# A second DMA queue for half of the gate and up weights of 26 experts

## The chip, the cores and the metric

The kernel runs on one core of a Trainium2 chip. The metric is the device time of one execution in microseconds; the time of a kernel is the median of its runs. TensorE is called PE, VectorE DVE, ScalarE ACT, GpSimd POOL; the sync engine (SP) computes nothing and issues most of the transfers. A q behind a name (SPq) stands for the engine's instruction queue.

## What is computed

One block of an encoder for 256 tokens of width 1024, in float32: a mixer (a short convolution and an attention with forget gates), and behind it a mixture of 32 experts, of which each token uses 4. The experts read by far the most bytes:

```python
def expert_block(args):
    xb, e = args
    gu = xb @ w_gate_up[e] + b_gate_up[e]          # (1024, 2048)
    x_glu, x_lin = jnp.split(gu, 2, axis=-1)
    x_glu = jnp.minimum(x_glu, SWIGLU_LIMIT)
    x_lin = jnp.clip(x_lin, -SWIGLU_LIMIT, SWIGLU_LIMIT)
    act = (x_glu * jax.nn.sigmoid(SWIGLU_ALPHA * x_glu)) * (x_lin + 1.0)
    return act @ w_down[e] + b_down[e]             # (1024, 1024)
```

## The kernel before

**Tasks.** After the mixer the kernel runs one task for each expert, 0 to 31, each with up to 64 tokens (more tokens of one expert would go to extra tasks at the end). PE's part of a task, in this order: the gate and up matmuls (L1479: 8 steps over the input width with 4 matmuls each; the bias matmuls, L1488, in the middle), the gathering of the next tokens (L1419), the summing of the last task's output into the result (L1450), the turning of the activations (L1428), the down matmuls (L1507: 8 steps with 2 matmuls each), and in even tasks the turning of a selection matrix (L1437). After task 15 a plan for the extra tasks is worked out. The last two tasks are interleaved: gate and up of 30, gate and up of 31, down of 30, down of 31.

**Places of the weights.** The weights of an expert come in six units of 2 MB, each with 16 KB for every one of 128 partitions: four for gate and up (gu0 to gu3, two steps each) and two for down (down 0 and down 1, four steps each). They go into 10 places in SBUF, in the order of UNITS; unit u takes place u % 10. So gu0 of expert e+2 takes the place of gu2 of expert e, gu1 that of gu3, gu2 and gu3 those of the two downs of e, and down 0 and down 1 those of gu0 and gu1 of expert e+1. PE counts up `gu_freed`, `gu_ready`, `down_freed` and `down_ready` when it has used a unit.

**The sync queue.** All units are issued by SP, in order, in one written-out loop over UNITS (L510; L477 where a unit comes in pieces). Ahead of each it waits until the unit that is in the place has been used (`wait_until_used`), and then issues the transfer, which counts up the semaphore of its place. PE waits for that semaphore ahead of the unit's first matmul.

**ScalarE's part of a task** (function `task` in the block of act): the sigmoid (L810), the copy of the gathered tokens (L797), the copy of the turned activations `act_T` (L814), the rounding of the down result `ys_high` (L818, `round_ys`, waits for `down_ready`), and in even tasks `sum_gates` (L805), two sums that wait for DVE's tile `back` (L1116), which waits for PE's turning at the task's end. Seven bodies of four tasks run in a loop of the hardware (`act.Fori`), then `last_body` with the last four tasks.

The kernel has 28 tasks of `E - TPB` and 4 in `last_body`; E is 32, TPB is 4, GU_UNITS is 4.

Of the kernel before, what the change touches and what calls it, by code (L numbers as in the profile page):

```python
# [36 lines left out]
E = 32  # L37
# [10 lines left out]
TPB = 4  # L48
BODIES = E // TPB
# [6 lines left out]
PLACES = 10  # L56
GU_ROWS, DOWN_ROWS = 2, 4
GU_UNITS, DOWN_UNITS = KD // GU_ROWS, KD // DOWN_ROWS
UNITS = [(e, kind, i) for e in range(E - 2) for kind, n in (("gu", GU_UNITS), ("down", DOWN_UNITS)) for i in range(n)]
UNITS += [(e, kind, i) for kind, n in (("gu", GU_UNITS), ("down", DOWN_UNITS)) for e in (E - 2, E - 1) for i in range(n)]  # L60
MASKED = -1e30
HUGE = 3e38

# [46 lines left out]
def chunks_done(u):  # L110

    return max(c for c in range(NCHUNK) if use_of(c) == u) + 1
# [7 lines left out]
def place_slot(n):  # L120

    return (MIXER_USES + 2 * n) % NSLOT if n < NSLOT // 2 else 2 * n


def unit_index(e, kind, i):

    return UNITS.index((e, kind, i))


def build(nc, x, g_mix, w_in, conv_w, b_f, w_conv_o, w_attn_o, w_out, g_ffn, g_ffn_cols, w_router,  # L130
          b_router, w_gate_up, b_gate_up, w_down, b_down, g_final, out):
    with ExitStack() as ctx:
# [3 lines left out]
        def sem(name):  # L136
            return ctx.enter_context(nc.semaphore(name))
# [143 lines left out]
        down_freed = sem("down_freed")  # L281
# [52 lines left out]
        down_ready = sem("down_ready")  # L334
# [50 lines left out]
        gu_k = w_gate_up.rearrange("e (i p j) n -> e i p (j n)", p=P, j=GU_ROWS)  # L385
        dn_k = w_down.rearrange("e (q p j) n -> e q p (j n)", p=P, j=DOWN_ROWS)

        def in_slot(u, k):

            return ring[:, u % NSLOT, :].rearrange("p (k n) -> p k n", k=k)  # L390

        def place_loaded(n):

            return slot_loaded[place_slot(n)] if n < NSLOT // 2 else late_loaded[n - NSLOT // 2]
# [17 lines left out]
        def pair_of_slots(s):  # L412

            return ring[:, s:s + 2, :].rearrange("p s n -> p (s n)")
# [24 lines left out]
        def spread(vector, n):  # L439

            return vector.rearrange("(a n) -> a n", a=1).broadcast_to([P, n])
# [4 lines left out]
        @block.sync  # L446
        def _(sp):
            for t in range(NT):
                sp.dma_start(x_res[:, t, :], x[0, P * t:P * t + P, :]).then_inc(x_loaded[t], 16)
                if t == 1:  # L450
                    sp.dma_start(g_mix_b[:, :], spread(g_mix, D)).then_inc(gmix_loaded, 16)
            for u in range(MIXER_USES):
                if u == 2:
                    sp.dma_start(w_fl[:, :, :], w_in_k[:, :, FORGET_COL:FORGET_COL + HEADS]).then_inc(small_loaded, 16)
                    sp.dma_start(bf_b[:, :], spread(b_f, HEADS)).then_inc(small_loaded, 16)
                    sp.dma_start(taps[:, :, :], conv_w).then_inc(small_loaded, 16)
                    sp.dma_start(br_b[:, :], spread(b_router, E)).then_inc(small_loaded, 16)
                if u >= NSLOT:
                    sp.wait_ge(low_ready, chunks_done(u - NSLOT))
                sp.dma_start(in_slot(u, 2 if u >= 2 * W_IN_GROUPS else 4), mixer_source(u)).then_inc(slot_loaded[u % NSLOT], 16)  # L460

            def weights(e, kind, i):
                return gu_k[e, i] if kind == "gu" else dn_k[e, i]

            def wait_until_used(e, kind, i):

                if kind == "gu":
                    sp.wait_ge(gu_freed if i < GU_UNITS - 1 else gu_ready, (GU_UNITS - 1) * e + i + 1 if i < GU_UNITS - 1 else e + 1)
                else:
                    sp.wait_ge(down_freed if i == 0 else down_ready, e + 1)  # L470

            def load_pieces(e, i, n, pieces):

                rows = pair_of_slots(place_slot(n)).rearrange("p (j n) -> p j n", j=DOWN_ROWS)
                source = dn_k[e, i].rearrange("p (j n) -> p j n", j=DOWN_ROWS)
                for lo, hi, signal in pieces:
                    sp.dma_start(rows[:, lo:hi, :], source[:, lo:hi, :]).then_inc(signal, 16)  # L477

            for u, (e, kind, i) in enumerate(UNITS):
                n = u % PLACES  # L480
                s = place_slot(n)
                if u < NSLOT // 2:
                    sp.wait_ge(low_ready, max(chunks_done(mixer_uses(s + a)[-1]) for a in range(2)))
                elif u == PLACES - 2:
                    sp.wait_ge(chunk_used, last_chunk(group("ya", 1)) + 1)
                elif u == PLACES - 1:
                    sp.wait_ge(chunk_used, NCHUNK)
                    sp.dma_start(ahead[:, :, :], dn_k[E - 1, 0].rearrange("p (j n) -> p j n", j=DOWN_ROWS)[:, 0:2, :])\
                      .then_inc(ahead_loaded, 16)
                    sp.wait_ge(merged_ready, 4)  # L490
                    sp.wait_ge(squares_summed, 2 * NT * 2)
                    sp.wait_ge(logits_ready, 1)
                elif u == PLACES:
                    sp.wait_ge(first_freed, 1)
                    load_pieces(e, i, n, ((0, 1, pieces_loaded[0]),))
                    sp.wait_ge(first_freed, 2)
                    load_pieces(e, i, n, ((1, 2, pieces_loaded[4]),))
                    wait_until_used(*UNITS[0])
                    load_pieces(e, i, n, ((2, 4, place_loaded(n)),))
                    continue  # L500
                else:
                    wait_until_used(*UNITS[u - PLACES])
                if (e, kind, i) == (E - 2, "down", 1):
                    load_pieces(e, i, n, ((0, 2, place_loaded(n)), (2, 4, pieces_loaded[1])))
                elif (e, kind, i) == (E - 1, "down", 0):
                    load_pieces(e, i, n, ((2, 4, place_loaded(n)),))
                elif (e, kind, i) == (E - 1, "down", 1):
                    load_pieces(e, i, n, ((0, 2, place_loaded(n)), (2, 3, pieces_loaded[2]), (3, 4, pieces_loaded[3])))
                else:
                    sp.dma_start(pair_of_slots(s), weights(e, kind, i)).then_inc(place_loaded(n), 16)  # L510
            sp.wait_ge(plan_ready, 1)
            bodies = sp.value_load(plan_i[0:1, XCOLS:XCOLS + 1], min_val=0, max_val=XBODIES)
            with sp.If(bodies > 0):
                with sp.Fori(0, bodies) as xt:
                    for j in range(TPB):
                        e = sp.value_load(plan_i[0:1, bass.ds(xt * TPB + j, 1)], min_val=0, max_val=E - 1)
                        sp.wait_ge(down_ready, xt * TPB + (E + j))
                        for n in range(GU_UNITS + DOWN_UNITS):
                            source = gu_k[e, n] if n < GU_UNITS else dn_k[e, n - GU_UNITS]
                            at = extra_place(n)  # L520
                            sp.dma_start(pair_of_slots(place_slot(at)), source).then_inc(place_loaded(at), 16)
            sp.wait_ge(gu_ready, bodies * TPB + E)
            sp.dma_start(g_final_b, spread(g_final, D)).then_inc(gfinal_loaded, 16)
            for t in range(NT):
                for half in range(2):
                    cols = slice(512 * half, 512 * half + 512)
                    sp.wait_ge(final_ready, 2 * t + half + 1)
                    sp.dma_start(out[0, P * t:P * t + P, cols], x_res[:, t, cols]).then_inc(out_stored, 16)
            sp.wait_ge(out_stored, 16 * 2 * NT)
# [3 lines left out]
        def _(pool):  # L533
# [25 lines left out]
            all_of(causal[:, :], 0.0)  # L559
            select(causal[:, P:2 * P], ALU.is_ge, MASKED, 0, -1, 1)  # L560
            step(pool.iota(iota_i[:, :], pattern=[[1, CAP + 1]], base=0, channel_multiplier=0))
# [93 lines left out]
        def _(act):  # L655
# [164 lines left out]
            def task(n, pair, parity, b):  # L820

                sigmoid(n)
                copy_gathered(pair + 1, 1 - parity, b)
                copy_act(n)
                round_ys(n, parity, b)
                if b == 0:
                    sum_gates(pair + 1, 1 - parity)
# [16 lines left out]
            def body(it):  # L844
                for j in range(TPB):
                    task(it * TPB + j, it * (TPB // 2) + j // 2, j // 2, j % 2)

            act.wait_ge(wrt_loaded, 16 * 3)
            for half in range(2):
                copy_gathered(0, 0, half, ps[6 + half])  # L850
            sum_gates(0, 0)
            with act.Fori(0, BODIES - 1) as it:
                body(it)
            last_body()
            act.wait_ge(plan_ready, 1)
            bodies = act.value_load(plan_i[0:1, XCOLS:XCOLS + 1], min_val=0, max_val=XBODIES)
# [800 lines left out]
```

## Time and profile before

| | |
|---|---|
| median of 3 runs | 1128.38 us (1127.55 to 1128.48) |
| the profiled execution | 1127.04 us |
| its span | 1125.1 us |
| PE, DVE, ACT busy | 1041.5, 296.6, 228.6 us |
| mean granted clock of TensorE | 0.992 |
| moved by DMA | 437.15 MB, mean 389 GB/s |

The time of an execution holds a little more than its span, which goes from the first to the last instruction. PE's busy time contains gaps between pipelined matmuls, so a high share does not say that PE sets the end.

### The profile page before, as it was taken

What the parts mean: (1) busy time and instruction counts of PE and PEld (TensorE: products, weight loads), DVE (VectorE), ACT (ScalarE), POOL (GpSimd) and SP (SyncE); (2) the same over time, 40 slices, a digit from 0 to 9 for tenths busy, and PEclk for the clock granted to TensorE, in tenths of its full rate; (3) what the DMA queues carried; (4) which work ended last, traced back from release to release, by engine and by line L of the source; (5) the groups of instructions that cost most, each with busy time, mean ns of one, the idle gap of its engine ahead of it and who ended that gap; (6) DMA issues with size and microseconds to landing.
All of it is one profiled execution on the core that took longest, in us unless ns stands there. A gap on an engine that the chain in (4) does not pass through costs nothing.

```text
span 1125.1 us, 13427 instructions
## 1 busy us (share of the span) xinstructions
PE 1041.5 (93%) x5698; PEld 518.9 (46%) x5698; DVE 296.6 (26%) x617; ACT 228.6 (20%) x528; POOL 73.4 (7%) x106
## 2 busy tenths in 40 slices
PE   8999999999999999998898889999988888989896
PEld 7988997443333333333333333443333333333332
DVE  5467666412121211212111021212111112121212
ACT  5456554311111111111111101111101111111112
POOL 3043732000000000000000000000000000000000
PEclk9999999999999999999999979999999999999999
DMA  9983545999999999999999999999999999999995
GB/s 331 387 314 113 215 163 207 355 418 428 427 427 428 428 428 428 428 428 428 428 428 428 428 428 428 428 428 428 428 428 428 428 428 427 428 428 428 427 426 211
DMA packets 44378, 437.15 MB, mean 389 GB/s; under 512 B 5408, under 2 KB 5408, under 8 KB 19488
## 3 DMA queue, kind: packets, MB, share of 16 engines
q1 hardware_dynamic: 43872, 435.23, 92.9%
q0 software_dynamic: 448, 1.06, 0.3%
q8 instruction: 47, 0.77, 0.3%
q14 instruction: 11, 0.09, 0.0%
HBM read 435.23 MB, written 1.05 MB: 388 GB/s over the span
## 4 chain that ended last, share of the span: by engine, by line
PE 57%; DMA 34%; DVE 3%; ACT 3%; issue 1%; POOL 1%; DVEq 0%; ACTq 0%; POOLq 0%
DMA ring<-in_w_gate_up 31%; PE ps L1479 20%; PE ps L1507 15%; PE ps L1260 9%; PE ps L1419 4%; DMA ring<-in_w_down 4%; PE ps L1450 2%; PE ps L1252 2%; PE ps L1428 1%; ACT act_T L814 1%; DVE w_low L895 1%; PE ps L1608 1%; ACT p_sb L775 1%; PE ps L1488 1%; DVE p_sb L1003 0%
## 5 line engine op out<-in xcount | busy, mean ns | idle before, releaser
L1479 PE MATMUL ps<-ring,xsT 128*64 128x512 f32 x2048 | 460.9, 597 | 44.4 <-DMA ring<-in_w_gate_up 41.5
L1479 PEld LDWEIGHTS ps<-ring,xsT 128*64 128x64 f32 x2048 | 143.3, 137 | 331.4 <-issue 258.2
L1507 PE MATMUL ps<-ring,act_T 128*64 128x512 f32 x1016 | 225.2, 595 | 21.6 <-ACT act_T L814 20.3
L1507 PEld LDWEIGHTS ps<-ring,act_T 128*64 128x64 f32 x1016 | 70.3, 137 | 154.9 <-issue 127.4
L1099 DVE TENSOR_SCALAR glu<-ps 128x512 f32<-128x512 f32 x32 | 22.1, 692 | 427.1 <-PE ps L1479 427.1
L810 ACT ACTIVATE sig<-glu 128x512 f32<-128x512 f32 x32 | 20.2, 631 | 499.5 <-DVE glu L1099 499.5
L1260 PE MATMUL ps<-hT,w_high 128*128 128x256 f32 x576 | 108.5, 288 | 0.9 <-DVEq L940 0.7
L1110 DVE SCALAR_TENSOR_TENSOR ys_low<-ps,slot_gate,ys_high 128x512 fp32r<-128x512 f32 x32 | 24.0, 750 | 297.8 <-ACT ys_high L818 297.8
L895 DVE TENSOR_TENSOR w_low<-ring,w_high 128x512 fp32r<-128x512 f32 x111 | 83.9, 769 | 58.9 <-ACT w_high L683 58.8
L1260 PEld LDWEIGHTS ps<-hT,w_high 128*128 128x128 f32 x576 | 89.3, 191 | 2.3 <-DVE hT L944 1.0
L683 ACT CAST w_high<-ring 128x512 fp32r<-128x512 f32 x112 | 68.0, 619 | 70.1 <-PE ps L1260 59.2
L1260 PE MATMUL ps<-hT,w_low 128*128 128x256 f32 x288 | 81.4, 282 | 0.0
L1419 PEld LDWEIGHTS ps<-pick,x_res 128*128 128x128 f32 x528 | 64.6, 196 | 26.5 <-issue 25.2
L1419 PE MATMUL ps<-pick,x_res 128*128 128x128 f32 x528 | 70.7, 288 | 0.5 <-DVE pick L1076 0.5
L818 ACT ACTIVATE ys_high<-ps,slot_gate 128x512 fp32r<-128x512 f32 x32 | 22.0, 688 | 224.8 <-PE ps L1507 224.8
L1260 PEld LDWEIGHTS ps<-hT,w_low 128*128 128x128 f32 x288 | 55.0, 191 | 0.0
L797 ACT ACTIVATE xsT<-ps,g_ffn_row 128x128 f32<-128x128 f32 x132 | 37.7, 369 | 25.3 <-PE ps L1419 25.3
L1450 PE MATMUL ps<-ys_high,back 64*128 64x512 f32 x132 | 29.7, 444 | 0.4 <-DVE ys_low L1110 0.4
L1450 PE MATMUL ps<-ys_low,back 64*128 64x512 f32 x132 | 26.2, 390 | 0.0
L1428 PE MATMUL ps<-ident,lin 128*128 128x128 f32 x128 | 24.0, 310 | 0.0
L814 ACT COPY act_T<-ps 128x512 f32<-128x512 f32 x32 | 18.8, 587 | 24.9 <-PE ps L1428 24.9
L1428 PEld LDWEIGHTS ps<-ident,lin 128*128 128x128 f32 x128 | 17.9, 210 | 12.2 <-DVE lin L1105 11.3
(243 smaller groups left out, 638.4 us busy)
## 6 DMA issues: line engine op xcount, KB each, us to landing
ring<-in_w_gate_up SPq DMA_DIRECT2D x128, 2048.0 KB, 41.9
ring<-in_w_down SPq DMA_DIRECT2D x60, 2048.0 KB, 42.4
ring<-in_w_in SPq DMA_DIRECT2D x20, 1024.0 KB, 14.4
ring<-in_w_down SPq DMA_DIRECT2D x5, 1024.0 KB, 41.6
ring<-in_w_out SPq DMA_DIRECT2D x4, 1024.0 KB, 5.7
ring<-in_w_conv_o SPq DMA_DIRECT2D x2, 1024.0 KB, 13.9
ring<-in_w_attn_o SPq DMA_DIRECT2D x2, 1024.0 KB, 14.1
ring<-in_w_down SPq DMA_DIRECT2D x4, 512.0 KB, 20.9
```

The lines of the kernel that those rows point to most:

```text
L683: act.copy(w_high[c % NSPLIT][:, :], chunk_in_ring(c)).then_inc(high_ready, 1)
L797: ins = act.activation(xsT[parity][:, 4 * half + k, :], bank[:, P * k:P * k + P], ACT.Copy, scale=g_ffn_row[:, i, j:j + 1])
L814: act.copy(out[:, :], bank[:, :]).then_inc(actT_ready, 1)
L895: dve.tensor_tensor(w_low[c % NSPLIT][:, :], chunk_in_ring(c), w_high[c % NSPLIT][:, :].bitcast(F32), ALU.subtract).then_inc(low_ready, 1)
L1110: dve.scalar_tensor_tensor(out=low[:, :], in0=bank[:, :], scalar=slot_gate[:, parity, b:b + 1], in1=high[:, :].bitcast(F32), op0=ALU.mult, ...
L1252: ins = pe.matmul(group_bank(g, t)[:, :], act_part, w_part[:, :], start=(k == 0 and i == 0), stop=False, skip_group_check=True)
L1260: ins = pe.matmul(bank, w_part[:, cols], act_part[:, k, :], start=(k == 0 and i == 0 and m % 2 == 0), stop=False, skip_group_check=True)
L1419: ins = pe.matmul(bank[:, P * k:P * k + P], rows, pick[:, t, :], start=(t == 0), stop=(t == NT - 1))
L1428: ins = pe.transpose(bank[:, P * c:P * c + P], column, ident[:, :])
L1450: ins = pe.matmul(ps[2 * t + half][:, :], back[parity][rows, b, P * t:P * t + P], part[rows, :], start=False, stop=False, skip_group_check ...
L1479: ins = pe.matmul(bank[lo:lo + 64, :], xsT[parity][:, k, stationary], ring[:, s + k % GU_ROWS, 512 * g:512 * g + 512], start=(k == 0), sto ...
L1507: ins = pe.matmul(out[64 * half:64 * half + 64, :], stationary[:, lo:lo + 64], w[:, 512 * half:512 * half + 512], start=(k == 0), stop=(k ...
```

## The change

For experts 2 to 27 (`SHARED`) the sync loop leaves out gu2 and gu3. ScalarE issues them on its own DMA queue: at the end of task e it issues the pair of expert e+2, behind `round_ys` and, in even tasks, `sum_gates`. Its loop of bodies is written out as 28 tasks. Places, semaphores and the number of bytes are the same.

```diff
+SHARED = range(2, E - TPB)
@@ sync
             for u, (e, kind, i) in enumerate(UNITS):
                 n = u % PLACES
                 s = place_slot(n)
+                if e in SHARED and kind == "gu" and i >= GU_UNITS // 2:
+                    continue
@@ scalar
+            def load_second_half(e):
+
+                act.wait_ge(down_freed, e - 1)
+                act.wait_ge(down_ready, e - 1)
+                for i in range(GU_UNITS // 2, GU_UNITS):
+                    n = unit_index(e, "gu", i) % PLACES
+                    act.dma_start(pair_of_slots(place_slot(n)), gu_k[e, i]).then_inc(place_loaded(n), 16)
+
...
-            with act.Fori(0, BODIES - 1) as it:
-                body(it)
+            for e in range(E - TPB):
+                task(e, e // 2, e // 2 % 2, e % 2)
+                if e + 2 in SHARED:
+                    load_second_half(e + 2)
             last_body()
```

## Rows read from the trace of the kernel before

**Rows 1.** The page, 40 equal slices and the chain that ended last.

```profile
DMA  9983545999999999999999999999999999999995
GB/s 331 387 314 113 215 163 207 355 418 428 427 427 428 428 428 428 428 428 428 428 428 428 428 428 428 428 428 428 428 428 428 428 428 427 428 428 428 427 426 211
...
PE 57%; DMA 34%; DVE 3%; ACT 3%; issue 1%; POOL 1%; DVEq 0%; ACTq 0%; POOLq 0%
```

**Rows 2.** Waits, all engines: us in total, times, longest us.

```profile
PE ps L1479 <- DMA ring<-in_w_gate_up: 41.5, 42, 1.3
```

**Rows 3.** Stretches: length, busy PE, PEld, DVE, ACT, POOL; PEclk, DMA share, GB/s.

```profile
300.00:480.00 180.00, 175.19 (x896) 71.47 (x892) 35.33 (x82) 23.91 (x61) 0.00 (x0) 1.00 1.01 428
480.00:640.00 160.00, 142.22 (x714) 56.71 (x712) 26.34 (x54) 20.19 (x53) 0.00 (x0) 1.00 1.01 428
```

**Rows 4.** Timeline of PE, starts of an even task and of the next even one.

```profile
341.02 7.09 PE L1479 MATMUL ps<-ring,xsT 128*64 128x512 f32 x32
...
393.41 7.09 PE L1479 MATMUL ps<-ring,xsT 128*64 128x512 f32 x32
```

**Rows 5.** Single unit transfers: issue ns, issued at us; under it us to landing.

```profile
L510 SPq DMA_DIRECT2D ring<-in_w_gate_up x1: 328/328/328, 185.4 to 185.4; - x1
DMA to landing us min/median/max: 7.7/7.7/7.7
...
L510 SPq DMA_DIRECT2D ring<-in_w_gate_up x1: 327/327/327, 224.1 to 224.1; - x1
DMA to landing us min/median/max: 13.4/13.4/13.4
...
L510 SPq DMA_DIRECT2D ring<-in_w_gate_up x1: 328/328/328, 232.4 to 232.4; - x1
DMA to landing us min/median/max: 10.2/10.2/10.2
...
L510 SPq DMA_DIRECT2D ring<-in_w_gate_up x1: 328/328/328, 262.3 to 262.3; - x1
DMA to landing us min/median/max: 14.6/14.6/14.6
```

**Rows 6.** Timeline of the sync queue, units of expert 2, merged.

```profile
220.71 15.41 SPq L510 DMA_DIRECT2D ring<-in_w_gate_up  x4
239.96 3.76 SPq L510 DMA_DIRECT2D ring<-in_w_down  x2
```

**Rows 7.** Timeline of ACT, end of task 0 and the sigmoid of task 5.

```profile
235.80 0.69 ACT L818 ACTIVATE ys_high<-ps,slot_gate 128x512 fp32r<-128x512 f32 x1 [7.19 <-PE ps L1507]
...
238.58 0.18 ACT L805 ACTIVATION_READ_ACCUMULATOR ps<-ps 128x1 f32 x1
...
356.18 0.63 ACT L810 ACTIVATE sig<-glu 128x512 f32<-128x512 f32 x1 [12.66 <-DVE glu L1099]
```

**Rows 8.** Stretches around the end of task 0, columns as in rows 3.

```profile
224.00:226.00 2.00, 2.00 (x18) 1.96 (x16) 1.75 (x3) 0.63 (x1) 0.00 (x0) 1.00 1.02 434
...
234.00:236.00 2.00, 2.00 (x13) 0.62 (x10) 0.00 (x0) 0.20 (x1) 0.00 (x0) 1.00 0.88 360
```

**Rows 9.** Issues of the sync queue by line: ns min/median/max, first and last start.

```profile
L460 SPq DMA_DIRECT2D ring<-in_w_in x20: 433/2557/5122, 2.2 to 51.3; - x20
```

**Rows 10.** Timeline of PE, gu2 of expert 29 to down 0 of expert 30.

```profile
1040.11 3.65 PE L1479 MATMUL ps<-ring,xsT 128*64 128x512 f32 x16 [0.80 <-DMA ring<-in_w_gate_up]
...
1064.94 3.65 PE L1479 MATMUL ps<-ring,xsT 128*64 128x512 f32 x16 [1.15 <-DMA ring<-in_w_gate_up]
...
1099.29 3.65 PE L1507 MATMUL ps<-ring,act_T 128*64 128x512 f32 x16 [1.33 <-DMA ring<-in_w_down]
```

**Rows 11.** Stretches after task 15, where the plan is made, columns as in rows 3.

```profile
646.00:650.00 4.00, 2.09 (x17) 1.19 (x14) 2.17 (x7) 0.69 (x1) 0.00 (x0) 1.00 1.00 426
650.00:654.00 4.00, 4.00 (x6) 1.66 (x6) 1.69 (x10) 0.00 (x0) 0.00 (x0) 0.53 1.00 426
...
662.00:666.00 4.00, 4.00 (x18) 1.28 (x16) 1.78 (x9) 0.00 (x0) 0.00 (x0) 0.76 1.03 438
```

## The prediction

> **What bounds the kernel now.** I read the page first. The engines of the DMA are full in nearly every slice after the sixth, at 427 to 428 GB/s, while the chain that ended last is 57% PE and 34% DMA [rows 1]. The reader is to see that a chain of PE pieces does not make PE the bound: a full transfer stream is the bound wherever PE ends up waiting for it. The waits say the same: PE stood 42 times for gate and up weights, 41.5 us in all and at most 1.3 us at once [rows 2]. The stretches show 428 GB/s both where PE hardly waits (300 to 480: 175.19 of 180 us busy) and where it does (480 to 640: 142.22 of 160) [rows 3]. So the stream of weights runs at one speed from about 240 us on, and PE first eats up a lead and then follows it.
>
> The two periods. Two tasks of PE without a DMA wait run from 341.02 to 393.41, 52.4 us, so 26.2 us a task [rows 4]. A task needs six units of 2 MB. The unit issued at 232.4 landed after 10.2 us, at 242.6; the one issued at 262.3 after 14.6, at 276.9; between them lie seven units (gu3 and both downs of expert 2, all four of expert 3), so 34.3 / 7 = 4.9 us a unit and 29.4 us a task [rows 5]. PE is thus 3.2 us a task faster than the stream. The whole run is stream-bound: a microsecond in which the stream stands still costs a microsecond at the end, unless it stands still anyway; a microsecond of PE costs nothing while a lead or a wait is there.
>
> **The change part by part.** Name T(e) the end of task e's last down matmul. Sync now issues gu2 of e+2 when the first down half of task e is used, and gu3 at T(e): for e = 0 at 232.4 and 235.8 (the merged row that starts at 220.71 holds gu0 to gu3 of expert 2) [rows 5, 6]. T(0) is 235.8, where ScalarE starts ys_high [rows 7]. After the change both stand on ScalarE behind round_ys, and for even e behind sum_gates too. That is 0.69 us for ys_high, and in an even task the wait for DVE's back tile and two sums until 238.58 + 0.18 = 238.8, 3.0 us after T(0) [rows 7]. So gu2 is issued 6.4 us later in task 0, gu3 3.0 us later; in odd tasks gu2 4.1 us and gu3 0.7 us later.
>
> What that costs depends on what is still under way. *Task 0*: the last unit issued before is gu1 of expert 2, at 224.1, and it landed after 13.4 us, at 237.5 [rows 5]. Sync's next, down 0, comes at 239.96, when task 1 has used its first gate unit [rows 6]. So nothing is under way when ScalarE issues at 238.8. Already before, the stream was near empty here: the DMA share falls to 0.88 in 234 to 236 [rows 8]. A unit issued into a nearly empty queue took 7.7 us to land (185.4) [rows 5], so this one lands at 238.8 + 7.7 = 246.5 instead of 242.6: the stream loses 3.9 us. *Task 1*: T(1) is 262.3, ScalarE issues at 263.0. Counting from 15 landed units at 246.5 (two experts and three units), 15 + 16.5 / 4.9 = 18.4 are down by then of the 20 issued, and the twentieth lands at 246.5 + 5 x 4.9 = 271.0. Sync's down 0 follows at about 266. No gap. *Task 2*: T(2) is about 288, issue at 291; before, 22 units had landed at 276.9, so with the delay 24.1 of 26 are down, and 9 us of work is under way. From there the backlog grows by 3.2 us a task. Cost of the later issue: 3.9 us once, nothing after. Bounds: no row shows a large transfer on ScalarE's queue. With nothing but the transfer itself (4.9 us) it would land at 243.7, a loss of 1.1; with the 10.2 us of the unit of 232.4, which still had one ahead of it, at 249.0, a loss of 6.4. I take 3.9, as the row of 185.4 is the nearest.
>
> *The order of landing.* The two queues now share the engines while ScalarE's two units move. No row of before shows two queues with large transfers at once. The ends: ScalarE first (9.8 us, sync stands still), or sync first. In the middle lies equal sharing, which I take, since both kinds have the same 16 KB rows: ScalarE's two units take 19.6 us and sync moves two in that time, then two more alone until 29.4. Then, in the stream-bound part, gu2 and gu3 land a task early and gu1 late. PE waits once a task, 3.2 us, at gu1, which lands 3.6 + 3.2 = 6.8 us after T(e). At T(e), 3.4 us of its transfer were open, so 3.3 units of task e+1 are down. For e = 26 that is 27 x 6 + 3.3 = 165.3 units. Before, unit 177 (gu2 of expert 29) released PE at 1040.1 [rows 10], so 165.3 falls at 1040.1 - 11.7 x 4.9 = 982.8, with the delay 986.7. Before, T(26) was about 972.7. PE is 14 us further behind, which matters only if it can't come back: ScalarE's last pair is that of expert 27, and after it the landing order is the old one. Three tasks at 26.2 give T(29) = 1065.3. Before, T(29) was 1064.94 - 1.15 - 3.65 = 1060.1; plus 3.9 is 1064.0. PE is 1.3 us late there, and the five waits from 1064.94 to 1099.29 (the first 1.15, the last 1.33) hold some 5.2 us [rows 10]. It comes back with some 4 us to spare: cost 0. With ScalarE first, PE lags by up to 5 us more, cost up to 1; sync first is a rival.
>
> *Places.* The second halves take the places of task e's downs, freed at T(e), as before. Sync's own next wait (gu0 of task e+1 used) is unchanged, and with the pair gone it reaches it earlier: 0. The two added waits, on down_freed and down_ready, are already fulfilled, as round_ys waited for the same: 0.
>
> *ScalarE.* It now issues two transfers a task. One costs 0.33 us on sync [rows 5]; the dearest row of a backed-up queue is 5.12 us [rows 9]. Behind them in its queue stands the next sigmoid, before which ScalarE sat idle for 12.66 us after an even task [rows 7]. Two issues, 0.7 to 10.2 us, fit: 0. Without that cover PE would wait for act_T by what exceeds 12.7 us. The loop becomes 28 written-out tasks: the same work; 0, behind the same idle time.
>
> *The rate.* The same bytes move. With two rings, gaps between units could close or turns between them cost something. Ends: 434 GB/s for two microseconds (224 to 226) [rows 8] and 387 (the page's second slice, where w_in comes in rows of 2 KB) [rows 1]. The second is far from this case. I take 428 GB/s, the steady row. Each per cent over the 26 x 19.6 = 510 us of sharing is 5.1 us.
>
> The Trainium skill, "DMA: Bandwidth & Descriptors", section "Issuing engines are not separate DMA queues", says that transfers of all issuers run on the same 16 engines, and that several issuers save only the time of issuing; by it the rate term is 0, as by the steady row, and no run yet shows it. The same page, section "Queues, rings and completion order", says that an engine takes turns between the queues with work; that would give the equal sharing, and no row of before shows it.
>
> **Sum.** Span 1125.1 + 3.9 + 0 = 1129.0. The profiled execution took 1127.04, 1.9 more than its span, and would take 1130.9; the median of the runs is 1128.38, 1.3 above it, so 1132.3 us.
>
> **Rivals.**
> - *Faster.* Two queues move more: 434 instead of 428 GB/s during the sharing, 1.4%, saves 7.2 us: 1128.4 + 3.9 - 7.2 = 1125.1. For: 434 occurs, and each unit's end might be hidden behind the other queue. Against: the DMA share is 1.00 to 1.01 already, so there is little left to fill [rows 3]. It breaks even at 0.8% (431 GB/s) and is measurable at 1.2%.
> - *No change.* The gap at 238 us is smaller than the rows say, or a gain of half a per cent pays for it: 1128.4 to 1130.6. Against: seven units in a row at 4.9 us right behind it show no idle stretch that could take the delay up.
> - *Slower by more.* The single wait of 3.2 us lowers TensorE's clock. In 646 to 650 PE was busy for 2.09 of 4 us, and the clock was 0.53 right after and 0.76 still in 662 to 666 [rows 11]; no wait of 1.3 us did that. Half clock for the 13 us seen there (650 to 663) costs 6.5 us of PE, more than the 3.2 to spare; every other task then takes 3.3 + 6.5 - 3.2 x 2 = 3.4 us over two stream periods, 1.7 a task, over some 15 tasks 25 us: 1157. Likelier in small: a rate lower by 1% (+5.1), or a lag beyond the 4 us: 1137 to 1140.
> - *Sync first.* ScalarE's pair moves only when sync's queue is dry; PE then waits at gu2 with all places full, and the stream stands for some 7 us a task (15.3 of PE less what is under way): 1128.4 + 24 x 7 = about 1296.
>
> **How the numbers follow.** Forecast (3.9, within 2.3 to 6) 0.50; faster 0.14; no change 0.22; slower by more 0.12; sync first 0.02. A measurement of this kernel tells 0.2%, 2.3 us, from nothing. So faster 0.14, same 0.22, slower 0.64. The likeliest case alone is 1130.7 to 1134.4. Below 1127 lies most of the faster case (0.12), above 1137 some 0.08: the range is 1127 to 1137.
>
> **What would show it.** After the change: the DMA share dips around 236 to 241; the first unit on ScalarE's queue is issued at 238.8 and lands near 247 or later; the stream keeps 428 GB/s; the waits for gate and up weights become fewer and longer (about 3 us, at gu1) and end near 1012; T(26) is some 14 us later than before, T(29) 4 to 5; the end is 3.9 later. Wrong it would be if GB/s moves by 1% in the shared stretch, if the clock falls in it, or if the wait at 1103 for the first down unit of expert 30 is gone.

## The result and the profile after

The changed kernel takes 1131.11 us (median of 11 runs, 1130.86 to 1131.48), the kernel before 1127.55 us (11 runs on the same chip, 1126.24 to 1128.48). The ratio is 1.0032, with a 95% interval of 1.0023 to 1.0041: slower by 3.6 us. The profiled execution took 1130.86 us with a span of 1129.1, 4.0 more than the 1125.1 of before. The forecast was 1132.3 us, within 1127 to 1137.

The first place to look is the end of task 0. These are the stretches of the changed kernel (length, busy PE, PEld, DVE, ACT, POOL, clock, DMA share, GB/s), which answer to [rows 8]:

```profile
234.00:236.00 2.00, 2.00 (x12) 0.71 (x8) 0.00 (x0) 0.32 (x1) 0.00 (x0) 1.00 0.14 57
236.00:238.00 2.00, 2.00 (x13) 0.70 (x12) 1.35 (x2) 0.58 (x2) 0.00 (x0) 1.00 0.00 0
238.00:240.00 2.00, 2.00 (x12) 0.64 (x10) 0.00 (x0) 0.65 (x4) 0.00 (x0) 1.00 0.80 156
```

The stream moved 360 GB/s in 234 to 236 before; now it stands still up to about 239. The stretch 222 to 250, first before and then in the changed kernel:

```profile
222.00:250.00 28.00, 27.32 (x140) 10.99 (x138) 4.02 (x6) 3.91 (x11) 0.00 (x0) 1.00 0.99 415
...
222.00:250.00 28.00, 27.32 (x142) 11.00 (x138) 4.02 (x6) 3.91 (x11) 0.00 (x0) 1.00 0.83 341
```

It carries 341 GB/s instead of 415, so 28 x 74 / 428 = 4.8 us of transfer are missing when that stretch ends.

The issues behind it, with the issue time and under each the time to landing, changed kernel, ScalarE's queue (to [rows 5]):

```profile
L857 ACTq DMA_DIRECT2D ring<-in_w_gate_up x1: 388/388/388, 237.9 to 237.9; - x1
DMA to landing us min/median/max: 9.5/9.5/9.5
...
L857 ACTq DMA_DIRECT2D ring<-in_w_gate_up x2: 334/394/455, 262.3 to 262.7; - x2
DMA to landing us min/median/max: 14.2/19.3/24.4
```

The first unit lands at 247.4 instead of 242.6. The timeline of ACT shows that it was issued earlier than I had said:

```profile
237.79 0.37 ACT L808 ACTIVATE ps<-ps 128x256 f32<-128x256 f32 x1 [1.42 <-DVE back L1129]
237.85 0.39 ACTq L857 DMA_DIRECT2D ring<-in_w_gate_up  x1
...
238.16 0.38 ACT L808 ACTIVATE ps<-ps 128x256 f32<-128x256 f32 x1
238.28 0.45 ACTq L857 DMA_DIRECT2D ring<-in_w_gate_up  x1
...
238.46 0.18 ACT L808 ACTIVATION_READ_ACCUMULATOR ps<-ps 128x1 f32 x1
```

The issue stands behind both sums in the program, but goes out while they still run, 0.06 us after the first of them starts: it is held by what they wait for, not by their end. The pair of expert 3 goes out in the same way at 262.29, 0.06 us after `ys_high` starts.

Elsewhere the stream has its old speed. The same stretches as [rows 3] and one near the end, changed kernel:

```profile
300.00:480.00 180.00, 168.37 (x850) 68.81 (x848) 32.21 (x70) 23.23 (x60) 0.00 (x0) 0.99 1.01 427
480.00:640.00 160.00, 143.81 (x700) 56.47 (x698) 26.80 (x62) 18.51 (x48) 0.00 (x0) 0.97 1.01 428
...
1015.00:1098.00 83.00, 79.88 (x408) 32.28 (x404) 16.09 (x39) 10.17 (x28) 0.00 (x0) 1.00 1.01 427
```

PE's waits look different though. From the waits of the changed kernel (us in total, times, longest), to [rows 2], and from its timeline of PE, to [rows 10]:

```profile
PE ps L1492 <- DMA ring<-in_w_gate_up: 37.1, 21, 4.2
```

```profile
482.88 3.65 PE L1492 MATMUL ps<-ring,xsT 128*64 128x512 f32 x16 [1.65 <-DMA ring<-in_w_gate_up]
490.13 3.65 PE L1492 MATMUL ps<-ring,xsT 128*64 128x512 f32 x16 [3.59 <-DMA ring<-in_w_gate_up]
517.37 3.65 PE L1492 MATMUL ps<-ring,xsT 128*64 128x512 f32 x16 [0.46 <-DMA ring<-in_w_gate_up]
542.13 5.35 PE L1492 MATMUL ps<-ring,xsT 128*64 128x512 f32 x16 [2.17 <-DMA ring<-in_w_gate_up]
550.00 5.32 PE L1492 MATMUL ps<-ring,xsT 128*64 128x512 f32 x16 [2.52 <-DMA ring<-in_w_gate_up]
...
845.25 6.17 PE L1492 MATMUL ps<-ring,xsT 128*64 128x512 f32 x16 [4.22 <-DMA ring<-in_w_gate_up]
...
963.31 5.17 PE L1492 MATMUL ps<-ring,xsT 128*64 128x512 f32 x16 [3.60 <-DMA ring<-in_w_gate_up]
...
987.96 7.09 PE L1492 MATMUL ps<-ring,xsT 128*64 128x512 f32 x32
...
1073.86 3.65 PE L1492 MATMUL ps<-ring,xsT 128*64 128x512 f32 x16 [0.17 <-DMA ring<-in_w_gate_up]
...
1103.23 3.65 PE L1520 MATMUL ps<-ring,act_T 128*64 128x512 f32 x16 [1.34 <-DMA ring<-in_w_down]
```

Half as many waits, the longest some three times as long, and the first ends at 393.8 us instead of 484.0. The last row is the one that counts: PE starts the first down unit of expert 30 at 1103.23 instead of 1099.29, 3.9 us later, released by a landing both times. From there to the end both traces run alike.

### The profile page after: what moved, and what is told of

It reads as the page before. It is cut to its first block, busy times and chain, and to the rows that moved or that the text cites. A ratio compares the mean times of both kernels' runs of the same rounds, so it can differ in the third digit from the quotient of the medians.

```text
span 1129.1 us, 13368 instructions
## 1 busy us (share of the span) xinstructions
PE 1049.0 (93%) x5698; PEld 524.2 (46%) x5698; DVE 297.0 (26%) x617; ACT 228.6 (20%) x528; POOL 73.1 (6%) x106
## 4 chain that ended last, share of the span: by engine, by line
PE 55%; DMA 36%; DVE 3%; ACT 3%; POOL 1%; issue 1%; another core or an unknown queue 0%; DVEq 0%; ACTq 0%; POOLq 0%
DMA ring<-in_w_gate_up 33%; PE ps L1492 26%; PE ps L1520 10%; PE ps L1273 9%; DMA ring<-in_w_down 4%; PE ps L1432 3%; PE ps L1265 2%; PE ps L1463 1%; PE ps L1441 1%; DVE w_low L908 1%; PE ps L1501 1%; ACT act_T L817 1%; ACT p_sb L778 1%; PE ps L1621 0%; DVE p_sb L1016 0%
## 5 line engine op out<-in xcount | busy, mean ns | idle before, releaser
L1492 PE MATMUL ps<-ring,xsT 128*64 128x512 f32 x2048 | 469.5, 610 | 39.2 <-DMA ring<-in_w_gate_up 37.1
L1492 PEld LDWEIGHTS ps<-ring,xsT 128*64 128x64 f32 x2048 | 148.7, 140 | 328.0 <-issue 280.3
## 6 DMA issues: line engine op xcount, KB each, us to landing
ring<-in_w_gate_up SPq DMA_DIRECT2D x76, 2048.0 KB, 41.5
ring<-in_w_gate_up ACTq DMA_DIRECT2D x52, 2048.0 KB, 17.2
```

Source lines behind the costliest of these rows:

```text
L1492: ins = pe.matmul(bank[lo:lo + 64, :], xsT[parity][:, k, stationary], ring[:, s + k % GU_ROWS, 512 * g:512 * g + 512], start=(k == 0), sto ...
```

## The experiments

Four kernels ask which of the three things in the change costs: the later issue, the second queue, or the number of units on it.

**On time.** ScalarE's queue for all 26 experts, but gu2 ahead of `round_ys` and gu3 right behind it.

```diff
                 copy_act(n)
+                if load is not None:
+                    load_unit(load, GU_UNITS // 2, down_freed)
                 round_ys(n, parity, b)
+                if load is not None:
+                    load_unit(load, GU_UNITS // 2 + 1, down_ready)
                 if b == 0:
                     sum_gates(pair + 1, 1 - parity)
...
-                if e + 2 in SHARED:
-                    load_second_half(e + 2)
```

> The same 52 units on ScalarE's queue, but each issued at the moment at which sync issued it before: gu2 ahead of round_ys, when the first down half has been used, gu3 right behind round_ys. Theory (the later issue alone costs): the stream has no empty stretch at 238 us, and the time is that of the kernel before, ratio 1.000, within 0.1%; the waits of PE stay few and long. Rival A (the second queue or the order of landing costs): the ratio stays at 1.003. Rival B (two queues move more, and hide part of the loss): the ratio is below 0.999.

Measured: 1127.31 us, ratio 0.9998 (0.9989 to 1.0007). ScalarE issues gu2 at 232.27, and the stretches show a dip like that of before, not a gap; later the waits of PE are few and long, as in the changed kernel, and the longest is longer still:

```profile
234.00:236.00 2.00, 2.00 (x12) 0.70 (x8) 0.00 (x0) 0.29 (x1) 0.00 (x0) 1.00 0.81 295
236.00:238.00 2.00, 2.00 (x13) 0.69 (x13) 1.35 (x2) 0.58 (x2) 0.00 (x0) 1.00 0.92 319
...
480.00:640.00 160.00, 141.78 (x695) 55.58 (x693) 26.82 (x62) 18.27 (x48) 0.00 (x0) 0.96 1.01 428
```

```profile
PE ps L1492 <- DMA ring<-in_w_gate_up: 39.4, 15, 6.0
```

So neither the second queue nor the other order of landing costs or brings anything that can be measured here. My expectation of few, long waits held too; both rivals fall.

**From expert 3.** `SHARED = range(3, E - TPB)`.

> Experts 3 to 27 on ScalarE's queue at the end of a task, expert 2 on sync as before. Theory: at the end of task 1 and later enough units are under way, so no empty stretch, ratio 1.000. Rival A (each late issue or each shared task costs a little): 50 of 52 units are still late, so 96% of the 3.6 us stay, ratio 1.003.

Measured: 1127.86 us, ratio 1.0004 (0.9995 to 1.0013). 50 of the 52 late units cost nothing that can be told from zero.

**Only expert 2.** `SHARED = range(2, 3)`.

> Only the pair of expert 2 on ScalarE's queue, at the end of task 0. Theory: the whole loss is here, span 3.9 us longer than before, ratio 1.0032, and PE's waits look like those before (some 42, at most 1.3 us). Rival A: with two of 52 units left next to nothing is lost, ratio 1.000.

Measured: 1131.79 us, ratio 1.0038 (1.0024 to 1.0052), span 1130.0. Two late units cost what 52 did, within the intervals. PE's waits are those of before in kind (47 times, at most 1.4 us). The stretch 222 to 250 carries 342 GB/s, as in the changed kernel.

**Sync late.** Nothing on ScalarE's queue; sync waits for the sums.

```diff
-SHARED = range(2, E - TPB)
+SHARED = range(0)
...
                     wait_until_used(*UNITS[u - PLACES])
+                    if (e, kind, i) == (2, "gu", 2):
+                        sp.wait_ge(slot_gate_ready, 4)
```

> No unit on ScalarE's queue; sync itself issues gu2 of expert 2 only when ScalarE has done the sums behind task 0 (238.8 us), gu3 right behind. Theory: lateness alone, without a second queue, costs the same, some 4 to 5 us (sync waits for the end of the sums, about 1 us later than ScalarE's own issue at 237.9), ratio 1.0035 to 1.0045. Rival C (ScalarE's queue is slow to start): sync's late issue costs less than 3 us.

Measured: 1132.76 us, ratio 1.0046 (1.0032 to 1.0060). Sync's unit was issued at 238.7 and took this long to land:

```profile
L515 SPq DMA_DIRECT2D ring<-in_w_gate_up x2: 327/380/432, 238.7 to 239.1; - x2
DMA to landing us min/median/max: 7.8/10.1/12.3
```

That is a hair above my 1.0035 to 1.0045. The loss appears with one queue alone, and the 7.8 us match the 7.7 that I had taken from [rows 5]. Rival C falls.

**Before the sums.** The pair right behind `round_ys`, ahead of `sum_gates`.

```diff
                 round_ys(n, parity, b)
+                if load is not None:
+                    load_second_half(load)
                 if b == 0:
                     sum_gates(pair + 1, 1 - parity)
```

> The pair of even tasks is issued ahead of sum_gates, right behind round_ys: for expert 2 at about 235.9 instead of 237.9 us, everything else as in the changed kernel. Theory (the empty stretch behind gu1 of expert 2 is the loss, microsecond for microsecond): 2 us of the 3.9 come back, span about 1127.2, ratio 1.0015. Rival (the loss is a fixed price of changing the queue at that point): ratio stays at 1.0032.

Measured: 1129.06 us, ratio 1.0018 (1.0010 to 1.0027), span 1127.3. The pair goes out at 235.81 and again the gap is shorter:

```profile
236.00:238.00 2.00, 2.00 (x13) 0.69 (x13) 1.35 (x2) 0.58 (x2) 0.00 (x0) 1.00 0.84 172
```

A scale with four points comes out of this. gu2 of expert 2 issued at 232.3, 235.8, 237.9 and 238.7 gives -0.1, +2.0, +3.6 (+4.4 with only expert 2) and +5.4 us against the kernel before of the same chips. In 222 to 250 these carry 405, 366, 341 (342) and 321 GB/s, so against 415 there are 0.7, 3.2, 4.8 and 6.1 us of transfer missing. The end follows the missing transfer, 0.4 to 1.2 us below it; where that part comes back isn't settled.

**Late with work under way.** What is the limit of "late is free"? As the changed kernel, but the pairs of experts 8 to 20 only behind the next task's sigmoid.

```diff
                 sigmoid(n)
+                if isinstance(n, int) and n + 1 in LATE:
+                    load_second_half(n + 1)
...
-                if e + 2 in SHARED:
+                if e + 2 in SHARED and e + 2 not in LATE:
```

> As the changed kernel, but the pairs of experts 8 to 20 are issued only behind the sigmoid of the next task, some 17 us after the end of the task instead of 1 to 3. Theory (lateness is free while sync's queue holds work: 21 us at the end of a task, less 17, plus the two down units issued meanwhile, so some 14 us): 13 pairs 14 us late cost nothing beyond the changed kernel, ratio 1.003. Rival (late units cost through PE): PE waits for gu2, the lag grows, and 13 times some microseconds appear, ratio above 1.006.

Measured: 1134.25 us with a spread of 1130.98 to 1138.19 over 6 runs, ratio 1.0072 (1.0055 to 1.0088). My theory missed: it gave 1.003. The rival had the size, above 1.006, but as a price of each late pair, and that fails below. The profiled execution happened to be the shortest, with a span of 1129.2 and no gap. So the two halves and the whole once more:

> The 17 us late issue for the pairs of experts 8 to 14 alone, used before the plan stage behind task 15. What is open: with 13 late pairs the executions spread from 1131 to 1138 us, the longer ones at a lower mean clock. Theory P (the price is made where half clock, after the plan stage, meets a late pair): here no spread, ratio 1.003 as the changed kernel. Theory Q (each late pair costs on average 0.4 us): 7 of 13 pairs, so 1.005.

> The 17 us late issue for the pairs of experts 15 to 20 alone, used around and behind the plan stage. Theory P: the whole spread of 1131 to 1138 us is here, ratio about 1.006 to 1.007, longer executions at a lower mean clock. Theory Q: 6 of 13 pairs, so 1.005, without a spread.

> The 13 late pairs once more, for the spread and another profile. Both theories: 1131 to 1138 us again, mean clock 0.971 in the longest and 0.979 in the shortest; a profile of a longer one would show a stretch in which the stream stands below 428 GB/s while TensorE is at half clock.

Measured: experts 8 to 14 alone (`LATE = range(8, 15)`) 1131.17 us, ratio 1.0036 (1.0022 to 1.0049); experts 15 to 20 alone (`LATE = range(15, 21)`) 1131.19, ratio 1.0035 (1.0022 to 1.0049); all 13 again 1136.52 (1134.16 to 1137.82), ratio 1.0083 (1.0069 to 1.0096). Theory P fails, since the second half alone has no spread to 1138; theory Q fails, since each half costs no more than the changed kernel. This time the profile caught a longer execution (span 1133.7), and it shows where its time goes. Its stretches behind task 15, where PE makes the plan:

```profile
672.00:680.00 8.00, 5.88 (x20) 3.73 (x20) 1.78 (x11) 0.00 (x0) 0.00 (x0) 0.50 1.01 428
680.00:688.00 8.00, 8.00 (x28) 2.31 (x26) 2.32 (x11) 0.00 (x0) 0.00 (x0) 0.71 0.40 129
688.00:696.00 8.00, 8.00 (x42) 2.60 (x38) 0.00 (x0) 0.00 (x0) 0.00 (x0) 1.00 0.98 418
```

A second empty stretch, as the last expectation asked for: 8 x (428 - 129) / 428 = 5.6 us of transfer missing, and the span is 4.6 us longer than in the changed kernel. The first matmul of the plan and the first of task 16 behind it, in this execution:

```profile
667.81 0.26 PE L1612 MATMUL ps<-ones,chosen_x 128*32 128x1 f32 x4 [1.67 <-DVE ys_low L1127]
...
679.59 9.56 PE L1496 MATMUL ps<-ring,xsT 128*64 128x512 f32 x32 [2.12 <-DVEq L1207]
```

PE frees no places while it makes the plan, 12 to 13 us. Sync's next unit (down 0 of expert 17) goes out when task 16 has used its first gate unit, and its time to landing tells how much was still under way: 7.7 to 7.8 us is that of an empty queue. The rows are those of the changed kernel, of the 13 late pairs in the shortest execution, and in the longer one:

```profile
L513 SPq DMA_DIRECT2D ring<-in_w_down x1: 328/328/328, 677.4 to 677.4; - x1
DMA to landing us min/median/max: 22.3/22.3/22.3
...
L513 SPq DMA_DIRECT2D ring<-in_w_down x1: 328/328/328, 679.4 to 679.4; - x1
DMA to landing us min/median/max: 9.8/9.8/9.8
...
L513 SPq DMA_DIRECT2D ring<-in_w_down x1: 327/327/327, 685.8 to 685.8; - x1
DMA to landing us min/median/max: 7.7/7.7/7.7
```

| kernel | plan begins | pair of expert 17 issued | sync's next unit issued | and landed after | GB/s in 680 to 700 |
|---|---|---|---|---|---|
| changed | 659.42 | 657.87 | 677.4 | 22.3 us | 429 |
| late 8 to 14 | 659.52 | 657.96 | 678.9 | 21.3 us | 428 |
| late 8 to 20, shortest | 659.75 | 690.92 | 679.4 | 9.8 us | 424 |
| late 15 to 20 | 661.59 | 692.76 | 681.2 | 9.0 us | 401 |
| late 8 to 20, longer | 667.81 | 697.29 | 685.8 | 7.7 us | 306 |

ScalarE's issue of the pair of expert 17, in the changed kernel and with the 13 late pairs in the shortest execution:

```profile
657.87 0.82 ACTq L857 DMA_DIRECT2D ring<-in_w_gate_up  x2
...
690.92 0.82 ACTq L861 DMA_DIRECT2D ring<-in_w_gate_up  x2
```

Two things come together. The first is that pair: behind the sigmoid of task 16 means behind the plan, so it is not 17 us late there but some 31 to 33. The second and third row have PE in the same place and differ by 11.5 us of work under way, of which that pair is 2 x 4.9 = 9.8. My theory had counted 14 us everywhere and had left the plan out. The second is how far PE runs behind the stream: with the pair missing, PE 2 us further behind loses 20 x 27 / 428 = 1.3 us of transfer (the medians, 1131.19 against 1131.11, don't show it), and 8 us further behind 5.6 us. In the changed kernel the pair is there, and by the same measure (22.3 less 7.7) some 14 us were still to spare, an estimate. Why PE gets so far behind only in some executions, and only with both halves, was not settled; in the long profile it went through more tasks at half clock before the plan (0.91 in 480 to 560, where the short one has 0.98), and over all 11 executions the mean clock goes from 0.979 in the shortest to 0.971 in the longest.

**Up to expert 29.** `SHARED = range(2, E - 2)`.

> Experts 28 and 29 too have their second halves on ScalarE's queue, so the old landing order comes back two tasks later. Theory (PE runs about 15 us behind its old place and needs several tasks with no wait, 3.2 us each, to come back): at the end of task 29 PE is some 12 us behind its place of before, of which the waits up to the first down unit of expert 30 give back 5.2, so the end is 6.8 us after that of before, 2.9 after that of the changed kernel: ratio 1.006. Rival (only the stream counts): 1.003 as in the changed kernel.

Measured: 1132.94 us, ratio 1.0053 (1.0040 to 1.0066), 5.9 us against 6.8 forecast. In its timeline of PE no wait for a unit is left near the end, where the changed kernel waits at 1103.23:

```profile
1099.45 7.04 PE L1492 MATMUL ps<-ring,xsT 128*64 128x512 f32 x32
1106.32 3.60 PE L1520 MATMUL ps<-ring,act_T 128*64 128x512 f32 x16
```

Here PE sets the end, not the stream: its lag is real and costs as soon as there are too few tasks to make it up.

**None shared.** `SHARED = range(0)`, ScalarE's loop still written out.

> ScalarE's loop written out as in the changed kernel, but every unit on the sync queue: the control. Both theories: ratio 1.000. If it isn't, the written-out loop has a price of its own.

Measured: 1127.29 us, ratio 1.0004 (0.9995 to 1.0013). The written-out loop is free.

## Why the prediction came out

**The stream is the bound: right.** Every loss traced is a stretch in which it stands or thins out, but for the one case in which PE's lag outlived the change of order.

**One gap of 3.9 us behind gu1 of expert 2, nothing later: right in place, in part lucky in size.** The end moved by 4.0 us in the span, 3.6 in the medians; expert 2 alone costs it all, the others nothing that can be measured. Two terms in it were off and nearly cancelled: ScalarE issues at 237.9, not at 238.8, as its queue doesn't wait for the end of the sums; and its unit takes 9.5 us to land, not 7.7, because sync's down unit, issued at 239.85, shares the engines with it; in the kernel in which ScalarE issued at 235.81, four microseconds ahead of that unit, it took 7.8. So it lands at 247.4 and not at 246.5, and the missing transfer is 4.8 us at 250, 0.9 more than the forecast. That only some 4 reach the end was in no term, and the close match of 3.9 and 4.0 is luck to that extent. The forecast of 1132.3 us is 1.2 too high for another reason: it had the profiled execution right (1130.9, measured 1130.86) and then added the 1.3 us by which the median of three runs of before, 1128.38, stood above its profiled one. In the changed kernel the median of 11 runs is only 0.25 above it.

**Equal sharing: right.** ScalarE's pair of 262.3 lands 14.2 us after its issue and the second, issued 0.4 us later, after 24.4: 10.6 us apart, about two of the 4.9 us that a unit takes alone. From 266 to 284 us ScalarE's queue moved 4.0 MB and sync's 3.7. The Trainium skill, "DMA: Bandwidth & Descriptors", section "Queues, rings and completion order", says that an engine takes turns between queues with work; the 10.6 us agree.

**The rate: right.** 427 to 428 GB/s with one queue and with two. The faster rival needed 431 to break even. The same page, section "Issuing engines are not separate DMA queues", says that a second issuer saves only time of issuing; the ratio of 0.9998 for the on-time kernel agrees.

**"PE waits once a task, 3.2 us, at gu1": wrong in its shape.** PE falls roughly into a pattern over two tasks: one with two waits (1.65 and 3.59 at 482.88 and 490.13, at gu0 and gu1), one with almost none (0.46); why two tasks is not shown. The sum, 5.7 us in two tasks against a forecast of 6.4, is near, and so is what hung on it: task 27 begins at 987.96 (forecast 986.7), gate and up of expert 30 at 1066.23 (forecast 1065.3), and the waits left from there on are 0.17 + 1.14 + 0.70 + 1.34 = 3.35 us (forecast some 4). The place of one given task is partly luck, as such a pattern moves PE some 2.4 us about its mean (5.24 us in the first task against 2.85). That the waits would end near 1012 was wrong: the last of that pattern ends at 963.31.

**The clock: the rival's cause was there, its price wasn't.** After waits of 2.17, 2.52 and 3.60 us the matmuls of the next unit took 5.2 to 5.4 us instead of 3.65 (0.68 of the full clock was granted from 542.13 to 547.48), after the longest wait, 4.22 us, 6.17; the mean clock fell from 0.992 to 0.979. By the prediction's own words ("Wrong it would be ... if the clock falls in it") this counts against it: it had put the term at nothing. I had priced the rival with 13 us at half clock, worked out from the plan stage; the rows show 1.5 to 2.5 us lost, and the 3.2 us a task that PE has to spare hide that. The on-time kernel has a mean clock of 0.973 to 0.980 and still the time of before. After 1.65 and 1.85 us, and even after 3.59 us at 490.13, the clock stayed up.

**Sync first: excluded** by ScalarE's median of 17.2 us from issue to landing, while sync's units took 38 to 41.5.

**ScalarE's own work: right.** Its 52 issues took 0.33 to 0.47 us each, far from the 5.12 us taken as the dearest, the idle time of 12.67 us before the next sigmoid still covers them, and the written-out loop costs nothing.

## What to carry to other kernels

Where a stream of transfers is the bound, an issue may be moved later only as long as the units already under way outlast the delay; count them at the leanest moment, which here is the first refill after the start and the pause in which the consumer frees nothing, not the steady part. An issue that hangs on the consumer's next step is as late as that step, pause and all. Here a second queue brought no bandwidth and no loss, but it changed the order of landing: the consumer runs further behind the stream, which is free only while enough units are under way and enough work without a wait follows.

## What the runs showed that I had not expected

A DMA issue on ScalarE's queue goes out while the activations ahead of it still run (237.85, with the second sum from 238.16 to 238.64). And a late issue has a cliff: 13 pairs issued behind the next sigmoid cost nothing beyond the changed kernel in the shortest execution and 7 us in the longest; the longer one that was traced has one more empty stretch, where the late pair of expert 17 and PE's lag meet the plan.
